# Five engine programs of a two-layer encoder: dropping waits that are already met, and the order of TensorE's waits

### What does this kernel compute?

```python
# layer 0, prompt (2048 tokens of 1024) and sample
z = rms_norm(h, norm_g) @ w_in                       # 1024 -> 3336 columns
o_a = sink_attention(rms_norm(q), rms_norm(k), v)    # banded, window 128, chunks of 64
c   = silu(causal_conv(b_qkv, hist, conv_w))         # width 4
o_b = gated_delta_rule(l2(bq), l2(bk), bv, beta, g)  # triangular solve per chunk of 64, state scan
h   = h + concat(o_a * silu(a_g), rms_norm(o_b) * silu(b_g)) @ w_out
# layer 1
u, gate = split(rms_norm(h, norm_c) @ w_in_c)
pooled  = trailing_means(u, (2, 4, 8, 16)) - u
y = h + ((pooled @ w_grp) * scale * silu(gate)) @ w_out_c
```

### What does the change do?

Each engine's program gets an object that keeps, for each semaphore, the highest value that it has waited for. A wait for that value or a lower one is left out. In TensorE's tasks `take(b)` moves ahead of the waits for data, in nearly all tasks. `LX` keeps its order, and so does `PC` of the first unit. Nothing else is changed: instructions, order of tasks and banks are the same. The tasks of all five engines call `on.wait_ge` in place of `e.wait_ge`.

```diff
+class Waits:
+
+
+    def __init__(self, e):
+        self.e = e
+        self.met = {}
+
+    def wait_ge(self, s, v):
+        if self.met.get(s.name, 0) < v:
+            self.met[s.name] = v
+            self.e.wait_ge(s, v)
...
         def tensor_program(e):
+            on = Waits(e)
             free = {}
 
             def take(b):
                 if b in free:
-                    s, v = free[b]
-                    e.wait_ge(s, v)
+                    on.wait_ge(*free[b])
...
             def PC(u, c, j):
                 b, = home["PC", u, c, j]
-                e.wait_ge(dve_xT0, tiles(u)[-1] + 1)
+                on.wait_ge(dve_xT0, tiles(u)[-1] + 1)
...
+                take(b)
                 if u == 1:
-                    e.wait_ge(pool_set, 12)
+                    on.wait_ge(pool_set, 12)
                 else:
-                    e.wait_ge(pool_ha, u - 1)
-                take(b)
+                    on.wait_ge(pool_ha, u - 1)
...
             def LR(u, m):
                 b, = home["LR", u, m]
+                take(b)
                 if m == 2:
-                    e.wait_ge(dve_X1, u + 1)
+                    on.wait_ge(dve_X1, u + 1)
                 else:
-                    e.wait_ge(act_X, n_x(u, m // 2))
-                take(b)
+                    on.wait_ge(act_X, n_x(u, m // 2))
...
             def LX(u, m):
                 a, b = home["LX", u, m]; fin = m == levels(u)[-1]
-                e.wait_ge(dve_R, n_lev(u, m))
+                on.wait_ge(dve_R, n_lev(u, m))
                 if m == 2:
-                    e.wait_ge(pool_Xt1, 1 + 2 * u)
+                    on.wait_ge(pool_Xt1, 1 + 2 * u)
                 else:
-                    e.wait_ge(act_Xt, n_xt(u, m // 2))
+                    on.wait_ge(act_Xt, n_xt(u, m // 2))
                 if u or not fin:
                     take(a)
...
             def DW(u, j):
                 b, = home["DW", u, j]; t = tiles(u)[j]; NT = size(t)
+                take(b)
                 if u:
-                    e.wait_ge(act_Xc, u)
+                    on.wait_ge(act_Xc, u)
                 else:
-                    e.wait_ge(act_Xt, n_xt(0, 8))
-                e.wait_ge(pool_kd, 2 * t + 2)
-                take(b)
+                    on.wait_ge(act_Xt, n_xt(0, 8))
+                on.wait_ge(pool_kd, 2 * t + 2)
```

More of the change, by code:

```diff
@@ L643, in PK @@
                 b, = home["PK", t]
+                take(b)
                 if t == 0:
-                    e.wait_ge(ld_w["kv"], 16)
-                take(b)
+                    on.wait_ge(ld_w["kv"], 16)
                 toks(b, W0("kv"), 264, xT0(t), size(t)).then_inc(pe_kv)
@@ L651, in G @@
                 b, = home["G", t, a]
+                take(b)
                 if t == 0:
-                    e.wait_ge(ld_w[("ag", "bg")[a]], 16)
-                take(b)
+                    on.wait_ge(ld_w[("ag", "bg")[a]], 16)
                 chan(b, W0(("ag", "bg")[a]), xT0(t), size(t)).then_inc(pe_g)
@@ L677, in AS @@
                 kT, _, n, bias = keys(t)[k]
+                take(b)
                 if k == 0 and g == 0:
-                    e.wait_ge(act_qkT, 3 * t + 3)
+                    on.wait_ge(act_qkT, 3 * t + 3)
                     if t == 0:
-                        e.wait_ge(ld_sbc, 16)
-                        e.wait_ge(ld_sk, 80)
+                        on.wait_ge(ld_sbc, 16)
+                        on.wait_ge(ld_sk, 80)
                     if t == 1:
-                        e.wait_ge(ld_bias, 16)
-                take(b)
+                        on.wait_ge(ld_bias, 16)
                 e.matmul(bank[b][0:n, 0:4 * NT], lhsT=identb[0:n, 0:n], rhs=bias[0:n, 4 * g:4 * g + 4, 0:NT], start=True, stop=False)
@@ L692, in AV @@
                 kv = keys(t)
-                e.wait_ge(act_p, n_as(t, g, len(kv) - 1))
+                take(b)
+                on.wait_ge(act_p, n_as(t, g, len(kv) - 1))
                 if g == 0:
-                    e.wait_ge(dve_kv, 4 * t + 2)
+                    on.wait_ge(dve_kv, 4 * t + 2)
                 if t == 0 and g == 0:
-                    e.wait_ge(pool_set, 12)
-                take(b)
+                    on.wait_ge(pool_set, 12)
                 for m in range(4):
@@ L742, in DY2 @@
                 b, = home["DY2", u]; NT = size(tiles(u)[0]); nt = len(tiles(u))
-                e.wait_ge(dve_gg, 4 * u + 2)
+                take(b)
+                on.wait_ge(dve_gg, 4 * u + 2)
                 if u == 0:
-                    e.wait_ge(ld_sf, 48)
-                take(b)
+                    on.wait_ge(ld_sf, 48)
                 g = gg[0:NT, 0:nt, :]
@@ L836, in LC2 @@
                 b, = home["LC2", u]
-                e.wait_ge(act_Rc, u)
-                e.wait_ge(act_Xt, n_xt(u, 32))
                 take(b)
+                on.wait_ge(act_Rc, u)
+                on.wait_ge(act_Xt, n_xt(u, 32))
                 for r, pc, j, h, cc in blocks(u):
@@ L881, in SB @@
                 a, b = home["SB", u, j]; t = tiles(u)[j]
-                e.wait_ge(act_z, t + 1)
-                e.wait_ge(pool_kd, 2 * t + 1)
                 take(a)
+                on.wait_ge(act_z, t + 1)
+                on.wait_ge(pool_kd, 2 * t + 1)
                 for h in range(4):
@@ L903, in SW @@
                 for s in range(4):
-                    e.wait_ge(act_Ss, s + 1)
-                    e.wait_ge(dve_wz, s + 1)
-                    e.wait_ge(pool_qz, s + 1)
+                    on.wait_ge(act_Ss, s + 1)
+                    on.wait_ge(dve_wz, s + 1)
+                    on.wait_ge(pool_qz, s + 1)
                     for h in range(4):
@@ L916, in SK @@
                 b, = home["SK", q]
-                e.wait_ge(act_z, 1)
-                e.wait_ge(pool_km, q + 1)
                 take(b)
+                on.wait_ge(act_z, 1)
+                on.wait_ge(pool_km, q + 1)
                 for h in range(4):
@@ L944, in O @@
                 b, = home["O", t, n]
-                e.wait_ge(ld_c[t % 2], 16 * (t // 2 + 1))
-                e.wait_ge(dve_catB, t + 1)
+                take(b)
+                on.wait_ge(ld_c[t % 2], 16 * (t // 2 + 1))
+                on.wait_ge(dve_catB, t + 1)
                 if t == 0:
-                    e.wait_ge(ld_wo0, 32)
-                take(b)
+                    on.wait_ge(ld_wo0, 32)
                 for k in range(8):
@@ L966, in EU @@
                 b, = home["EU", q, n]
-                e.wait_ge(dve_xT1, q + 1)
+                take(b)
+                on.wait_ge(dve_xT1, q + 1)
                 if q == 0:
-                    e.wait_ge(ld_w1["u%d" % n], 32)
-                take(b)
+                    on.wait_ge(ld_w1["u%d" % n], 32)
                 toks(b, WU[n], 512, xT1[q % 2], size(put(q))).then_inc(pe_u1)
                 if q >= NTP - 1:
-                    e.wait_ge(dve_u32, 2 * (q - NTP + 1) + n + 1)
+                    on.wait_ge(dve_u32, 2 * (q - NTP + 1) + n + 1)
                 free[b] = (act_u1, 2 * q + n + 1)
@@ L977, in EP @@
                 b, = home["EP", q, n]; t = put(q); NT = size(t); cu, pr = ubf[q % 3], ubf[(q - 1) % 3]
-                e.wait_ge(act_u1, 2 * q + n + 1)
+                take(b)
+                on.wait_ge(act_u1, 2 * q + n + 1)
                 if q == 0:
-                    e.wait_ge(ld_bnd, 16 * 2)
+                    on.wait_ge(ld_bnd, 16 * 2)
                 if t == 0:
-                    e.wait_ge(ld_bnd, 16 * 4)
-                take(b)
+                    on.wait_ge(ld_bnd, 16 * 4)
                 for c in range(4):
@@ L1001, in EG @@
                 b, = home["EG", q, n]
+                take(b)
                 if q == 0:
-                    e.wait_ge(ld_w1["g%d" % n], 32)
-                take(b)
+                    on.wait_ge(ld_w1["g%d" % n], 32)
                 chan(b, WG[n], xT1[q % 2], size(put(q))).then_inc(pe_g1)
@@ L1009, in EM @@
                 b, = home["EM", q, n]; NT = size(put(q))
-                e.wait_ge(act_p1, 2 * q + n + 1)
+                take(b)
+                on.wait_ge(act_p1, 2 * q + n + 1)
                 if q == 0:
-                    e.wait_ge(ld_w1["m"], 32)
-                take(b)
+                    on.wait_ge(ld_w1["m"], 32)
                 for c in range(4):
@@ L1022, in EO @@
                 b, = home["EO", q, n]
-                e.wait_ge(dve_m1, 8 * q + 8)
+                take(b)
+                on.wait_ge(dve_m1, 8 * q + 8)
                 if q == 0:
-                    e.wait_ge(ld_w1["o%d" % n], 32)
-                take(b)
+                    on.wait_ge(ld_w1["o%d" % n], 32)
                 toks(b, WO1[n], 512, mgT, size(put(q))).then_inc(pe_out1)
@@ L1113, in AT @@
                 b, = home["AT", t]; NT = size(t)
-                e.wait_ge(pe_qk, t + 1)
+                on.wait_ge(pe_qk, t + 1)
                 if t:
-                    e.wait_ge(pe_s, n_as(t - 1, 1, nkb(t - 1) - 1))
+                    on.wait_ge(pe_s, n_as(t - 1, 1, nkb(t - 1) - 1))
                 else:
```

(134 more changed lines are left out.)

437 lines of the change are left out of this document (216 added, 221 removed).

### What does the profiler show before the change?

One profiled execution on the slowest core, in us unless ns is written; L12 is line 12 of the kernel. 1 busy time (PEld: TensorE's weight loads), 2 busy tenths in 40 slices (PEclk: granted clock), 3 DMA queues, 4 the chain that ended last, 5 costly groups with the idle time before them and its releaser, 6 DMA issues.

```text
span 827.0 us, 25776 instructions; the slowest of 8 cores (809.9 to 827.0 us)
## 1 busy us (share of the span) xinstructions
PE 705.7 (85%) x8611; PEld 499.4 (60%) x8611; DVE 564.9 (68%) x1336; ACT 484.2 (59%) x983; POOL 226.4 (27%) x287
## 2 busy tenths in 40 slices
PE   1384787888988988989998877999999999999986
PEld 1254456466677666857766645666675676676553
DVE  0266686799997979999985753576577466546534
ACT  2236685468777959877747734644673674465330
POOL 6022121732541322172120422061035023211100
PEclk9996799599999999999999896999999999999999
DMA  8992101250364032021469775414344232423412
GB/s 154 196 181 76 54 2 65 89 153 36 82 122 113 1 110 86 2 91 53 122 160 194 148 179 164 146 62 139 110 135 143 89 109 99 136 97 103 127 43 76
DMA packets 39829, 87.83 MB, mean 106 GB/s; under 512 B 7503, under 2 KB 12879, under 8 KB 37910
## 3 DMA queue, kind: packets, MB, share of 16 engines
q1 hardware_dynamic: 35222, 68.01, 25.2%
q0 software_dynamic: 4480, 18.18, 13.7%
HBM read 75.31 MB, written 29.04 MB: 126 GB/s over the span
## 4 chain that ended last, share of the span: by engine, by line
PE 54%; DMA 16%; issue 10%; DVE 9%; ACT 5%; POOL 3%; SPq 1%; DVEq 1%; ACTq 0%; POOLq 0%
PE psb L610 15%; PE psb L605 10%; DMA hd<-t_hx 7%; PE psb L629 6%; PE psb L952 4%; DMA t_EA<-xp 2%; DVE t_EA L1325 2%; DMA rd<-t_EA 2%; PE psb L1017 2%; DMA yp<-t_EA 1%; DMA t_EA<-hd 1%; DMA sav<-t_EA 1%; PE psb L760 1%; PE psb L816 1%; PE psb L801 1%
## 5 line engine op out<-in xcount | busy, mean ns | idle before, releaser
L610 PE MATMUL psb<-t_Wab,t_EA 128*128 128x512 bf16 (+3 forms) x816 | 179.3, 367 | 4.9 <-DVE t_EA L1595 1.9
L605 PE MATMUL psb<-t_EA,t_Wab 128*128 128x128 bf16 (+1 forms) x2272 | 138.6, 221 | 7.2 <-DVE t_EA L1325 1.9
L605 PEld LDWEIGHTS psb<-t_EA,t_Wab 128*128 128x128 bf16 x2272 | 130.2, 100 | 12.8 <-issue 10.6
L610 PEld LDWEIGHTS psb<-t_Wab,t_EA 128*128 128x128 bf16 (+1 forms) x816 | 76.7, 99 | 77.3 <-issue 12.0
L629 PE MATMUL psb<-t_EA,t_Wab 128*128 128x259 bf16 x768 | 104.8, 285 | 12.3 <-DVE t_EA L1308 3.6
L1325 DVE SCALAR_TENSOR_TENSOR t_EA<-psb,t_par,t_EA 128x256 f32<-128x256 f32 x216 | 93.9, 473 | 3.2 <-ACT t_EA L1084 2.8
L629 PEld LDWEIGHTS psb<-t_EA,t_Wab 128*128 128x128 bf16 x768 | 73.8, 101 | 31.0 <-issue 15.9
L1666 POOL TENSOR_TENSOR t_r<-t_r,t_half 128x10 f32<-128x10 f32 (+1 forms) x17 | 34.1, 2009 | 99.3 <-DVE t_r L1340 99.3
L1132 ACT ACTIVATE t_EA<-psb,t_negM 128x512 bf16<-128x512 f32 (+2 forms) x72 | 45.8, 660 | 17.4 <-PE psb L687 15.3
L1595 DVE SCALAR_TENSOR_TENSOR t_EA<-psb,t_scale_h,t_EA 128x128 bf16<-128x128 f32 (+1 forms) x136 | 37.0, 339 | 24.5 <-PE psb L1017 23.6
L1485 DVE TENSOR_TENSOR t_R<-psb,t_cb 128x512 bf16<-128x512 f32 (+1 forms) x43 | 28.7, 668 | 33.6 <-PE psb L801 33.1
(11 more groups left out here) (281 smaller groups left out, 1530.7 us busy)
## 6 DMA issues: line engine op xcount, KB each, us to landing
t_hx<-xp SPq DMA_DIRECT2D x32, 256.0 KB, 3.0
hd<-t_hx SPq DMA_DIRECT2D x32, 256.0 KB, 3.5
t_EA<-hd SPq DMA_DIRECT2D x16, 512.0 KB, 3.9
yp<-t_EA SPq DMA_DIRECT2D x16, 512.0 KB, 3.1
t_EA<-xp SPq DMA_DIRECT2D x15, 512.0 KB, 4.4
t_Wab<-wab POOLq DMA_DIRECT2D x6, 1024.0 KB, 30.7
rd<-t_EA SPq DMA_DIRECT2D x21, 256.0 KB, 2.9
cd<-t_EA SPq DMA_DIRECT2D x16, 256.0 KB, 4.8
```

What stands on the lines that cost most here:

```text
L605: i = e.matmul(bank[b][:, c * NT:(c + 1) * NT], lhsT=W[:, k, c * 128:(c + 1) * 128], rhs=xT[:, k, 0:NT], start=(k == 0), stop=(k == 7))
L610: i = e.matmul(bank[b][0:NT, 0:n], lhsT=xT[:, k, 0:NT], rhs=W[:, k, 0:n], start=(k == 0), stop=(k == 7))
```

### How long did it take before?

| | |
|---|---|
| median of 3 runs | 829.18 us |
| the profiled execution's own time | 828.64 us |
| its span | 827.0 us |
| spans of the 8 cores | 809.9 to 827.0 us |
| mean granted TensorE clock, core shown | 0.952 |
| instructions in all | 25776 |
| VectorE, ScalarE, GpSimd busy | 68%, 59%, 27% |
| chain that ended last | PE 54%, DMA 16%, issue 10%, DVE 9%, ACT 5%, POOL 3% |

### Faster or slower?

Run time went down by 1.2%.

| | before | after |
|---|---|---|
| median | 829.10 us | 820.52 us |
| ratio, with 95% interval | | 0.9882 (0.9847 to 0.9916) |
| profiled execution, its span | 828.64, 827.0 us | 819.88, 818.3 us |
| spans of the 8 cores | 809.9 to 827.0 us | 806.3 to 818.3 us |
| instructions | 25776 | 24397 |

What follows compares the result with a forecast made beforehand. TensorE was taken to bound the kernel, most firmly in the second half, with hand-over idling between 100 and 600 us. The sum was 829 - 7 - 1 - 1, or 820 us, with 806 to 831 us as the range.

Steps and rivals of the forecast that it cites:

- The full stage gains 1 to 2 us at most: Where TensorE is saturated, 600 to 800 us: a met wait costs at most about 0.01 us, so 1 to 2 us gained at most.
- About 0.1 us for each wait behind the one that ended the idle time: Where TensorE stands still at a hand-over: each wait behind the one ending the idle time costs some 0.1 us.
- 7 us from TensorE's hand-overs: About a hundred hand-overs on TensorE lie on the path, some with nothing to drop; a mean of 0.07 us gives 7 us.
- 1 or 2 us from the other engines: Hand-overs of ScalarE and VectorE: they drop waits but run ahead of them while busy, so 1 or 2 us gained.
- The data wait last as part of the gain: On TensorE the change also lets the data wait end last; the forecast names this without a size of its own.
- The way to slower, 837 us: Where the bank comes free last, the data wait behind it adds 0.1 us; 80 such places and few dropped waits give 837 us.

### Why the time fell, and what the prediction had right

The main cause of the 8.6 us is the hand-over between engines, where met waits that were issued again stood behind the wait that ended the idle time. Every wait is an instruction of its own in the engine's queue. When an engine stands idle on one wait, each wait that still stands behind it, though long met, delays the start: 0.10 to 0.11 us on TensorE (0.14, 0.25 and 0.35 us from release to start with none, one and two behind) and 0.07 us on VectorE (0.10, 0.17 and 0.24 us). The change took 1379 of 25776 instructions out, all of them waits. That the place is what counts is shown by adding two waits to each group of the changed kernel: on TensorE the ratio to the kernel before was 1.018 with them behind the last wait and 0.9956 with them ahead of the first; on ScalarE and VectorE 1.0172 and 0.9919. The gain lies from the 400th to the 4000th matmul, 321.3 us before and 312.3 us after.

A part of these 9.0 us goes with TensorE's clock, which the forecast left out. In that stage the clock stood at its lower level (1.2 of 2.4 GHz) for 35.4 us before and 25.5 us after, in the mean of the cores. Among the cores of one kernel, over all ten kernels, a microsecond more at the lower level goes with 0.44 us more for the stage. By that, as an estimate, some 4 of the 9 us go with the clock; between the kernel with the new order alone and the one with all drops in the old order, on one chip, it is 30.5 and 26.4 us at the lower level, and an estimated 1.8 of the 7.6 us by which that stage is shorter. Whether the shorter hand-overs raised the clock, or the clock differed by chance, stays open, as no run held it fixed. The same estimate leaves 11 of the 14 us between behind and ahead on ScalarE and VectorE in that stage, and 7 of the 11 us on TensorE, so the place counts either way.

The Trainium skill, "Perfetto Trace Analysis", in its section on sequencer-only instructions, has the sequencer wait, execute and push before it is ready to fetch the next. The step of 0.07 to 0.11 us for each wait behind the ending one agrees with such a series.

The points of the forecast of 820 us, with 806 to 831 as range, in turn:

- **The full stage gains 1 to 2 us at most; 1 us stands in the sum.** Not shown, and not excluded. From the 5200th to the 8000th matmul the eight cores took 221.2 us before and 221.4 us after, in the mean, but the clock stood at its lower level for 0.4 and 4.3 us of it. The cores that kept the full clock took 220.8 us before and 219.4 us after, with a spread of some 4 us among the cores. That a met wait is nearly free where TensorE's queue has work ahead of it has a limit: with two extra waits in each group, cores at the full clock took 223.4 us (ahead) and 224.5 us (behind) for the same stage.
- **About 0.1 us for each wait behind the one that ended the idle time.** Right, read from two hand-overs of 0.14 and 0.35 us and confirmed by the steps above.
- **7 us from TensorE's hand-overs: about a hundred at a mean of 0.07 us.** With the drops on TensorE alone, in the old order, the kernel took 0.9935 (0.9899 to 0.9971) of the time before, 5.4 us. The term holds within the interval. Its two factors were not measured apart. On the chain that ended last, on the slowest core, the pieces of "issue" just ahead of TensorE's work between the 400th and the 4000th matmul add up to about 10 us in 47 pieces before and 5 us in 29 after, which suggests fewer places than a hundred, with more at each.
- **1 or 2 us from the other engines, because they run ahead while they are busy.** By its ratio this is the term that was too small, and its reason was half wrong. The drops on the four other engines alone gave 0.9964 (0.9921 to 1.0007), 3.0 us, and their stage from the 400th to the 4000th matmul was 3.3 us shorter than that of the kernel with the new order alone on the same chip, where TensorE's drops alone made it 2.4 us shorter. That single ratio can't be told from no gain, but two extra waits behind on ScalarE and VectorE cost 21 us more than ahead, so hand-overs on these engines do lie on the path. VectorE is busy 82 to 94% between 100 and 400 us, and still paid 0.07 us for each wait behind where its next instruction waited for a result that it had just made itself. That the total came out at 8.6 us is luck in part: by these ratios TensorE's term was 1.6 us too large and this one 2.0 us too small for the 1 us in the sum, and the clock was in neither.
- **The data wait last as part of the gain.** The forecast put the new order beside the drops without a price of its own. The order alone gave 0.9999 (0.9963 to 1.0034). The likely reason is that it put a met wait behind the bank's as often as it moved one out of the way of the data; this was not counted. With all drops in the old order the ratio was 0.9908, with the order 0.9882; the intervals overlap, so whether the order helps once waits are few stays open.
- **The way to slower, 837 us, where TensorE's PSUM bank comes free last and the data wait stands behind it.** It did not come. With the new order and no wait dropped the ratio was 0.9999, so such places, if they cost, were made up for.

### What carries over to other kernels?

Look in the chain of waits at the "issue" piece between a result and the start that it releases: if it is longer than the shortest of its kind, count the waits behind the one that ended last, drop those that the engine has already made, and put the others ahead of it. Expect a gain where engines hand over one to another, and little or none where the queue is full. Changing the order of waits without dropping any gave nothing here (ratio 0.9999).

### What did the runs show of the hardware that was not expected?

- The price of a wait behind is larger than its record. The trace gives each semaphore instruction 51 ns on TensorE, 21 ns on VectorE and 17 ns on ScalarE, but the start moves by 0.10 to 0.11 us on TensorE and 0.07 us on VectorE. Records that follow each other start 0.11 and 0.07 us apart, so the step is the distance of the records and not their length.
- The 769 waits that TensorE lost are 39 us of such records (769 x 51 ns) and brought 5.4 us, so most of a queue's waits are passed while the engine works.
- Waits ahead are not always free. On TensorE, with 1664 of them, the ratio was 0.9956 and not 0.9882, and the full stage took 223.4 us and not 219.4 us on cores at the full clock; on ScalarE and VectorE the 3802 extra ones gave 0.9919, whose interval overlaps that of the change.
- The stage with the heavy transfers (4000th to 5200th matmul) was not shorter: 116.6 us before and 117.6 us after. In both a store lies on the chain there, 17.74 us of `hd<-t_hx` before and 17.80 us of `rd<-t_EA` after, where such stores take 3.5 and 2.9 us in the median.
- A missing matmul record looks like idle time. On the slowest core with two waits behind, the timeline has 0.28 us of idle time ahead of a group that shows three of its four matmuls; core 7, with all four, has 0.13 us there.
